# Twenty of forty later conditioning pairs projected inside the first feed-forward layer, one summing matmul a pair

## What was changed

In the input stage there are now two pairs a step (16), in the scan one pair in each of the first four steps (4), and the remaining twenty are projected inside the first feed-forward layer: the partial products after the first third of a gate unit, the sum after the first third of the following value unit. Each half of a pair now takes two of the four column groups, so a pair is 16 matmuls of 128 columns in place of 8 of 256, the copied piece is half as wide, and one matmul against a wider mask (`STK2`, 18 columns) sums both halves. Late pairs have one buffer (`ADAL`); ScalarE issues the next load when the partial products are done. The down projection waits for the late modulations before it uses the bank again.

```diff
-P_STEP = (2, 3, 4, 4, 4, 3, 4, 4)
+P_STEP = (2, 2, 2, 2, 2, 2, 2, 2)
-NG = (96 - ADA0) // 2
+NL = FC - 2
+NG = (96 - ADA0) // 2 - NL
+ADAL0 = ADA0 + 2 * NG
-G_SCAN = (2, 2, 2, 2, 2, 1, 1)
+G_SCAN = (1, 1, 1, 1, 0, 0, 0)
...
+def carries(n, i):
+    return U_STEP[n] == 2 or i != 1
...
+        ADAL = sb("ADAL", [128, 2, 1024])
...
+            def pair_partial(units, out):
+                for i in range(KC // 2):
+                    for g in range(4):
+                        k = 2 * i + g % 2
+                        m = pe.matmul(out[32 * g:32 * (g + 1), :], SCP[:, k, :], units[:, g // 2, 128 * k:128 * (k + 1)],
+                                      start=i == 0, stop=i == KC // 2 - 1, skip_group_check=True)
+                return m
...
-                for i in range(2):
-                    m = pe.matmul(out[:, 9 * i:9 * (i + 1)], EVA[:, a % 2, 128 * i:128 * (i + 1)], STK[:, :],
-                                  start=True, stop=True, skip_group_check=True)
-                m.then_inc(s_asum, 1)
+                pe.matmul(out, EVA[:, a % 2, :], STK2[:, :], start=True, stop=True, skip_group_check=True)\
+                    .then_inc(s_asum, 1)
...
-            def up_unit(n, slot, u):
+            def up_unit(n, slot, u, after_first=None):
                 pe.wait_ge(s_unit, n + 1)
                 for t in range(3):
                     pe.wait_ge(s_ev, 3 * u + t - 5)
                     up_half(slot, t, 0)
                     up_half(slot, t, 4).then_inc(s_up, 1)
+                    if t == 0 and after_first:
+                        after_first()
+
+            def late_partial(i):
+                pe.wait_ge(s_lin, 16 * (i + 1))
+                if i:
+                    pe.wait_ge(s_dev, D_F0 + 24 * (i // 2) + 2)
+                else:
+                    pe.wait_ge(s_ev, 3 * UP_F0 + 12)
+                pair_partial(ADAL, BK[6][:, TH:TH + 128]).then_inc(s_lada, 1)
+
+            def late_sum(i):
+                pe.wait_ge(s_lpart, i + 1)
+                if i:
+                    pe.wait_ge(s_lmod, i)
+                pe.matmul(BK[7][:, TH:TH + 18], EVA[:, 0, :], STK2[:, :], start=True, stop=True, skip_group_check=True)\
+                    .then_inc(s_lsum, 1)
...
-                    third_of_u(m, 0, 4)
-                    pair(a)
+                    if carries(n, i):
+                        pair(a)
+                        a += 1
                     third_of_u(m, 4, 8).then_inc(s_up, 1)
...
-                            up_unit(n0 + off, (n0 + off) % 4, u0 + up_n * (i + 1) + q)
+                            off, uu = up_n + per * i + q, up_n * (i + 1) + q
+                            late = (lambda: (late_partial, late_sum)[uu % 2](uu // 2 - 2)) if li == 0 else None
+                            up_unit(n0 + off, (n0 + off) % 4, u0 + uu, late)
...
+                    if li == 0:
+                        pe.wait_ge(s_lmod, min(2 * i + 2, NL))
...
+            def load_late(i):
+                act.dma_start(ADAL[:, :, :], wada[bass.ds(ADAL0 + 2 * i, 2), :, :].rearrange("a p n -> p a n"))\
+                    .then_inc(s_lin, 16)
+
+            def late_partial(i, more):
+                act.wait_ge(s_lada, i + 1)
+                if more:
+                    load_late(i + 1)
+                act.activation(EVA[:, 0, :], BK[6][:, TH:TH + 128], ACT.Copy).then_inc(s_lpart, 1)
+
+            def late_mod(i):
+                act.wait_ge(s_lsum, i + 1)
+                for h in range(2):
+                    u = ADAL0 + 2 * i + h
+                    m = act.activation(MOD[:, bass.ds(u, 1), :].rearrange("p a b -> p (a b)"),
+                                       BK[7][:, TH + 9 * h:TH + 9 * (h + 1)], ACT.Identity, bias=BADA[:, bass.ds(u, 1)])
+                m.then_inc(s_lmod, 1)
+
-            def ffn_rows(c, u, rows_done):
+            def ffn_rows(c, u, rows_done, late, more):
                 for i, vg in enumerate((1, 0)):
                     if vg == 0:
                         act.wait_ge(s_g2, rows_done)
                     for t in range(3):
                         act.wait_ge(s_up, 3 * (u + i) + t + 1)
                         ffn_row(c, vg, t, BK[3 * i + t], CROWS[0])
+                        if late and t == 0:
+                            if i == 0:
+                                late_partial(c - 2, more)
+                            else:
+                                late_mod(c - 2)
```

More of the change, by code:

```diff
@@ L57 @@
 ADA0 = 16
-NG = (96 - ADA0) // 2
+NL = FC - 2
+NG = (96 - ADA0) // 2 - NL
+ADAL0 = ADA0 + 2 * NG
 G_U = sum(P_STEP)
-G_SCAN = (2, 2, 2, 2, 2, 1, 1)
+G_SCAN = (1, 1, 1, 1, 0, 0, 0)
+assert sum(G_SCAN) + G_U == NG
 U_S5, U_GLU, U_UP, U_SC = 8, 16, 4, 6
@@ L117, in trunk_kernel @@
         MOD = sb("MOD", [128, 96, 9])
-        IDN = sb("IDN", [128, 128])
+        BADA = sb("BADA", [128, 96])
+        SCP = sb("SCP", [128, KC, 32])
+        EVA = sb("EVA", [128, 2, 128])
+        STK2 = sb("STK2", [128, 18])
         ONES = sb("ONES", [128, 128])
@@ L129, in trunk_kernel @@
         early = ExitStack()
+        IDN = sb("IDN", [128, 128], F32, early)
         ADA = sb("ADA", [128, 2, 2, 1024], F32, early)
-        BADA = sb("BADA", [128, 96], F32, early)
         SC = sb("SC", [128, KC, 9], F32, early)
-        SCP = sb("SCP", [128, KC, 32], F32, early)
-        EVA = sb("EVA", [128, 2, 256], F32, early)
         STK = sb("STK", [128, 9], F32, early)
@@ L201, in trunk_kernel @@
         SMP = sb("SMP", [128, 2, KC, NS])
-        PS = sb("PS", [128, 2, TH])
+        ADAL = sb("ADAL", [128, 2, 1024])
+        PS = ADAL[:, 0, 0:2 * TH].rearrange("p (a t) -> p a t", a=2)
         U0, U1 = ROWS[:, 0, :], ROWS[:, 1, :]
@@ L244, in trunk_kernel @@
         s_mod = sem("ada_pair_modulations_taken")
+        s_lin = sem("late_ada_pair_loaded")
+        s_lada = sem("late_ada_pair_partial_done")
+        s_lpart = sem("late_ada_partial_sums_taken")
+        s_lsum = sem("late_ada_pair_summed")
+        s_lmod = sem("late_modulations_taken")
         s_raw = [sem(f"raw_unit_loaded{i}") for i in range(2)]
@@ L254, in trunk_kernel @@
         s_ones = sem("masks_ready")
+        s_stk = sem("pair_stack_ready")
         s_pw = sem("power_tables_ready")
@@ L476, in _ @@
             pool.memset(EPST[:, :], EPS)
+            pool.memset(STK2[:, :], 0.0)
             pool.memset(ONES[:, :], 1.0 / D).then_inc(s_ones, 1)
@@ L653, in _ @@
         def _(pe):
+            def pair_partial(units, out):
[5 more added lines that the diff above has]
+                return m
             def ada_partial(a, out):
                 pe.wait_ge(s_adain[a % 2], 16 * (a // 2 + 1))
[L657 to L662, removed]
+                pair_partial(ADA[:, a % 2], out).then_inc(s_ada, 1)
             def ada_sum(a, out):
                 pe.wait_ge(s_apart, a + 1)
-                for i in range(2):
-                    m = pe.matmul(out[:, 9 * i:9 * (i + 1)], EVA[:, a % 2, 128 * i:128 * (i + 1)], STK[:, :],
-                                  start=True, stop=True, skip_group_check=True)
-                m.then_inc(s_asum, 1)
+                pe.matmul(out, EVA[:, a % 2, :], STK2[:, :], start=True, stop=True, skip_group_check=True)\
+                    .then_inc(s_asum, 1)
             def up_half(slot, t, k0, k1=None):
@@ L697, in first_partial @@
                     pe.wait_ge(s_fmod, f - 1)
[L698 to L704, removed]
+                pair_partial(FIRST[f], BK[6 + f % 2][:, 0:128]).then_inc(s_fprod, 1)
             def first_sum(f):
                 pe.wait_ge(s_fev, f + 1)
[L709 to L712, removed]
+                pe.matmul(BK[6 + f % 2][:, 256:274], EVA[:, f % 2, :], STK2[:, :], start=True, stop=True,
+                          skip_group_check=True).then_inc(s_ftr, 1)
             def first_u(p):
@@ L730, in _ @@
                 if p == 0:
-                    pe.wait_ge(s_cst, 16 * N_CST)
+                    pe.wait_ge(s_stk, 1)
                 first_sum(2 * p)
@@ L805, in pair @@
                     pe.wait_ge(s_mod, a - 1)
-                ada_partial(a, BK[4 + a % 2][:, 0:256])
+                ada_partial(a, BK[4 + a % 2][:, 0:128])
             def third_of_u(m, k0, k1):
@@ L835, in _ @@
                             to_tokens(0)
-                        if U_STEP[n] == 2:
-                            pair(a)
-                            a += 1
                     pe.wait_ge(s_unit, 2 + m // 3 + 1)
@@ L842, in _ @@
                     third_of_u(m, 0, 4)
-                    pair(a)
+                    if carries(n, i):
+                        pair(a)
+                        a += 1
                     third_of_u(m, 4, 8).then_inc(s_up, 1)
-                    m, a = m + 1, a + 1
+                    m += 1
                 if n == KC - 1:
@@ L943, in _ @@
                     pe.wait_ge(s_mod, a)
-                    ada_partial(a, BK[7][:, 0:256])
+                    ada_partial(a, BK[7][:, 0:128])
                 if j + 2 < KC:
@@ L957, in _ @@
```

(35 more changed lines are left out.)

## The program it belongs to

```python
mods = (jax.nn.silu(c) @ p['w_ada'] + p['b_ada']).reshape(n, DEPTH, 2, 3, D_MODEL)
for i in range(DEPTH):
    shift, scale, gate = mods[:, i, 0, 0], mods[:, i, 0, 1], mods[:, i, 0, 2]
    h = modulate(x, shift, scale)
    m = s5_mixer(h, ...) if i % 2 == 0 else short_conv_mixer(h, ...)
    x = layer_norm(ALPHA * x + gate * m, ...)
    shift, scale, gate = mods[:, i, 1, 0], mods[:, i, 1, 1], mods[:, i, 1, 2]
    h = modulate(x, shift, scale)
    f = conv_ffn(h, ...)          # up to 2 x 2816, 3-tap causal conv, gelu(gate) * value, down
    x = layer_norm(ALPHA * x + gate * f, ...)
```

## Where the time went without the edit

| what | value |
|---|---|
| time, median of 3 runs | 2495.62 us (2492.9 to 2502.27) |
| span of the profiled execution | 2496.2 us |
| mean granted TensorE clock | 0.985 |
| TensorE busy, share of the span | 96% |
| VectorE / ScalarE / GpSimd busy | 65% / 27% / 41% |
| DMA rate in the first six of 40 slices | 297, 286, 325, 235, 308, 154 GB/s |
| DMA rate in the slices after | 26 to 76 GB/s |
| chain of waits, 60 to 345 us: two longest waits for conditioning loads | 8.60 and 9.29 us |

### Profiler output for the unedited kernel

The page is one execution under the profiler, slowest core; times in us unless marked ns, Lnnn a source line. Parts: engine busy times, 40 slices in busy tenths (PEclk is TensorE's granted clock), DMA queues, the critical chain, the costliest instruction groups (busy, mean ns, idle before and its releaser), DMA issues.

```text
span 2496.2 us, 39804 instructions
## 1 busy us (share of the span) xinstructions
PE 2394.8 (96%) x16096; PEld 2297.9 (92%) x16096; DVE 1620.3 (65%) x2075; ACT 681.4 (27%) x1383; POOL 1021.5 (41%) x569
## 2 busy tenths in 40 slices
PE   7888999999999999999999999999999999999996
PEld 5777889989999999999988999998999999999994
DVE  7677943367766666666764553576766676666676
ACT  5333521154222122222224101125222221211224
POOL 5500034247444443344425533435644443434330
PEclk9898999999999999999999999999999999999998
DMA  7886941111111111111111111111111111111102
GB/s 297 286 325 235 308 154 43 35 34 60 43 51 43 51 39 41 50 51 51 43 35 40 61 50 43 51 34 35 51 51 47 47 43 51 43 51 43 43 26 76
DMA packets 79120, 197.18 MB, mean 79 GB/s; under 512 B 27376, under 2 KB 35056, under 8 KB 78832
## 3 DMA queue, kind: packets, MB, share of 16 engines
q1 hardware_dynamic: 62544, 154.13, 18.1%
q10 hardware_dynamic: 16416, 40.70, 4.7%
HBM read 175.57 MB, written 19.23 MB: 78 GB/s over the span
## 4 chain that ended last, share of the span: by engine, by line
PE 81%; DVE 7%; ACT 3%; DVEq 3%; issue 2%; DMA 2%; POOL 1%; POOLq 1%; SPq 0%; ACTq 0%
PE bank L679 16%; PE bank L681 16%; PE bank L680 16%; PE bank L997 8%; PE bank L999 7%; PE bank L998 7%; PE bank L986 1%; DVEq L2183 1%; PE bank L988 1%; PE bank L987 1%; PE bank L659 1%; PE bank L816 1%; DVE ROWS L2181 1%; PE bank L818 1%; PE bank L817 1%
## 5 line engine op out<-in xcount | busy, mean ns | idle before, releaser
L679 PE MATMUL bank<-HH,WH 128*128 128x344 f32 x2712 | 868.7, 320 | 0.0
L680 PE MATMUL bank<-HL,WH 128*128 128x344 f32 x2712 | 867.2, 320 | 0.0
L681 PE MATMUL bank<-HH,WL 128*128 128x344 f32 x2712 | 867.2, 320 | 0.0
L483 POOL TENSOR_TENSOR WH<-RAW,ZERO 128x1024 fp32r<-128x1024 f32 x178 | 368.0, 2068 | 1187.1 <-PE bank L681 532.5
L485 POOL TENSOR_TENSOR WL<-RAW,WH 128x1024 fp32r<-128x1024 f32 x178 | 505.9, 2842 | 13.9
L681 PEld LDWEIGHTS bank<-HH,WL 128*128 128x128 f32 x2712 | 510.6, 188 | 0.0
L679 PEld LDWEIGHTS bank<-HH,WH 128*128 128x128 f32 x2712 | 510.3, 188 | 0.0
L680 PEld LDWEIGHTS bank<-HL,WH 128*128 128x128 f32 x2712 | 510.2, 188 | 0.0
L2024 DVE SCALAR_TENSOR_TENSOR X<-bank,MOD,X 128x344 f32<-128x344 f32 (+1 forms) x480 | 274.0, 571 | 325.2 <-PE bank L999 240.9
L997 PE MATMUL bank<-GH,WH 128*128 128x344 f32 x1248 | 408.9, 328 | 10.3 <-DVE X L2048 8.0
L999 PE MATMUL bank<-GH,WL 128*128 128x344 f32 x1248 | 400.4, 321 | 0.0
(11 more groups left out here) (343 smaller groups left out, 2700.9 us busy)
## 6 DMA issues: line engine op xcount, KB each, us to landing
RAW<-in_wstream SPq DMA_DIRECT2D x188, 512.0 KB, 3.3
ADA<-in_wada ACTq DMA_DIRECT2D x38, 1024.0 KB, 6.6
s_pack<-PKA SPq DMA_DIRECT2D x7, 832.0 KB, 7.0
PKA<-s_pack SPq DMA_DIRECT2D x10, 512.0 KB, 4.7
XRAW<-in_xT SPq DMA_DIRECT2D x8, 516.0 KB, 15.4
X<-in_xT SPq DMA_DIRECT2D x1, 4128.0 KB, 12.2
ADA<-in_wada SPq DMA_DIRECT2D x4, 1024.0 KB, 8.3
UALL<-in_wada SPq DMA_DIRECT2D x4, 1024.0 KB, 17.5
```

The lines of the kernel that those rows point to most:

```text
L483: pool.tensor_tensor(WH[:, slot, :], RAW[:, slot % 2, :], bc(ZERO[:, :], [128, 1024]), ALU.add).then_inc(s_hi, 1)
L679: pe.matmul(o, wh, hh, start=k == 0, stop=False)
L680: pe.matmul(o, wh, hl, start=False, stop=False)
L681: m = pe.matmul(o, wl, hh, start=False, stop=k == KC - 1)
```

## Forecast, written ahead of the run

It took TensorE, loads and VectorE to limit the input stage, VectorE the scan, and TensorE (498.9 of 500 us) the feed-forward layer. -30 + 32 + 45 = +47 us gave 2542 us, between 2512 and 2566.

## Measured

Change in run time: +2.0%.

The changed kernel takes 2548.32 us (median of four runs, 2547.58 to 2549.26) against 2497.12 us for the kernel before on the same chip: a ratio of 1.0195, with a 95% interval of 1.0178 to 1.0211. It is 51 us slower. The span of its profiled execution is 2545.8 us, the mean granted TensorE clock 0.975 (0.985 before).

A forecast was written before the change was run, and what follows sets the result against it.

The forecast's parts named there:

- Late pairs on a full TensorE: First feed-forward layer: twenty moved pairs at about 1.6 us each add 32 us to a TensorE already full.
- The stand at the sum: First feed-forward layer: TensorE waits about 5 us for ScalarE's copy in each of nine chunk pairs, 45 us.
- My case for the other side: VectorE's chain shortens, ScalarE comes earlier, the sum's wait is absorbed: -45 + 32 gives 2483 us; chance of faster 0.06.
- The early gain: Input stage and scan: twelve pairs fewer save 26 us, eight fewer perhaps 4 us, together 30 us.
- The two waits for loads: Input stage: the chain's waits of 8.60 and 9.29 us for pairs' loads should mostly go.

## Review

### Why the prediction was right: the wait at the late sums and the full TensorE outweighed the early gain

The forecast was 2542 us, between 2512 and 2566; measured were 2548. The main cause of the 51 us is the new work and the new wait in the first feed-forward layer, where TensorE had been busy 498.9 of 500 us: with the twenty late pairs left out the kernel took 2480 us, 68 us less than the changed kernel's 2548, and with only the sum moved one third of a unit later it took 2513 us, 36 us less. A "pair" is two conditioning units of 128 columns, and the "sum" is the matmul that adds up its partial products; a "chunk pair" is the layer's step from one down projection to the next, and nine of them follow a down projection; a "stand" is time in which TensorE waits. The terms, one by one:

- **Late pairs on a full TensorE: forecast 32 us (1.6 us each), measured 27.** With the sum one third later nothing waits, and a chunk pair takes 71.2 us against 68.5 before: 1.35 us a pair, twenty pairs. The step was right and its size near.
- **The stand at the sum: forecast nine times 5 us, 45 us, measured nine times 2.2 us, 20 us.** The mechanism was right: TensorE works its list in order, the sum stands after the value unit's first third, and ScalarE copies its operand only after finishing the chunk before. With the sum one third earlier the stands grew to 6.0 us and the time to 2592 us; one third later they vanished. TensorE was ready for the sum 16.5 us after the start of the up unit, as forecast. The size was off because I took ScalarE's moment from the trace of before, 19.8 us after that start. In the changed kernel it came after 17.6 us, since VectorE's convolution ahead of it ran faster (below); the copy itself also took 0.3 us and not the 0.5 counted. My case for the other side, that ScalarE comes earlier and the wait goes, thus came half true.
- **Slower matmuls after the stands: not forecast, about 13 us.** Taking the stands away saved 33.6 us over nine chunk pairs, of which the stands themselves are 20.2. For the rest, the same 4502 matmuls kept TensorE busy 653.9 us with the stands and 640.5 us without. Most of it is the granted clock: it fell from 2.4 to 1.2 GHz after seven of the nine stands, whose chunk pairs took 75.2 us against 73.8 of the other two, about 10 us in all; it was 1.00 through the layer with the stands gone. The Trainium skill's page "TensorE: Matmul & The Clock Gate" (Part 1: The HAM clock gate) says that the clock is set by how busy the engine has been lately; the trace agrees in that the clock of this layer fell after stands of 2.26 us and stayed up without them.
- **A first wait: not forecast, 3.0 us.** The first late pair writes into a bank that ScalarE had not yet emptied.
- **The early gain: forecast 30 us, measured 15 in the profile** (18 us by the time without the late pairs). This step was mis-sized by a factor of two. For the input stage I had 20 us of TensorE for twelve pairs and 17.9 us of waits for their loads, and I cut these 38 us to 26 for VectorE's sake without a row that gave the cut; the scan was to give 4 us. Twelve input pairs alone were worth 14 us (2480.5 us without them, 2494.5 with them), the scan's eight nothing (2494.4 us without them), the cheaper form with its single sum about 3 us. The two waits for loads did go from the chain of waits, but TensorE waited for VectorE's constants instead: 22.1 us ahead of the constants' first product, 10.7 before; and the granted clock of the stage fell from 0.93 to 0.88. One such wait in the changed kernel's timeline, which ends as VectorE writes the constant:

```profile
109.39 0.76 DVE L1885 SCALAR_TENSOR_TENSOR PKA<-TP 128x576 f32<-128x576 f32 x1
...
110.25 1.10 PE L786 MATMUL bank<-PKA,BD 128*32 128x128 f32 x16 [6.55 <-issue]
```

  With all sixteen remaining pairs of the input stage left out as well, only 5.9 us more went, and TensorE then waited 33.0 us there.

The sum of the measured terms is -15 + 27 + 20 + 13 + 3 = 48 us, of 51; where the last 3 us lie stays open.

That the kernel got slower follows from the mechanism. That the forecast came within 6 us is luck, because its errors offset each other: the gain was 15 us too large and 16 us of slower matmuls and first wait were missing, while the stand was 25 us and the late pairs' work 5 us too large.

### What to carry to other kernels

Before work is moved from a stage with several limits into one where a single engine is full, price both ends by leaving the work out: here a pair was worth 1.2 us in the input stage (14 us for the first twelve, 5.9 us for the sixteen after them), nothing in the scan (eight left out changed the time by 0.1 us), and cost 1.35 us in the feed-forward layer even without any wait, so that moving the twenty cost 27 us and gave 15 to 18. When an engine that works in order needs a copy by another one, read from the timeline when that other engine is free, not how busy it is: ScalarE was busy a quarter of the time and yet came 2.2 us too late nine times, and putting the sum 3.8 us later was worth 36 us. And a place that is free for twelve pairs need not be free for 21: the scan took twelve for nothing and grew by 11 us with nine more, as VectorE's waits for ScalarE there grew from 1.3 to 14.4 us.

### What the runs showed of the hardware

VectorE's instructions on eight elements a partition in the convolutions took 0.2 us or about 2 us, by what GpSimd was doing. In the whole trace of the kernel before there are 184 of them: the 52 with no GpSimd instruction in flight beside them took 0.21 to 0.23 us, and of the other 132 eight took 0.22 to 0.30 us and the rest 1.67 to 2.40. In that kernel, the two of one convolution fall into GpSimd's split of a weight unit, and end with its instructions:

```profile
729.56 2.05 POOL L483 TENSOR_TENSOR WH<-RAW,ZERO 128x1024 fp32r<-128x1024 f32 x1 [0.78 <-PE bank L681]
729.78 1.85 DVE L2182 SCALAR_TENSOR_TENSOR ROWS<-STF,CWF,ROWS 128x8 f32<-128x8 f32 x1
731.69 2.39 POOL L485 TENSOR_TENSOR WL<-RAW,WH 128x1024 fp32r<-128x1024 f32 x1
731.81 2.29 DVE L2186 SCALAR_TENSOR_TENSOR ROWS<-STF,CWF,ROWS 128x8 f32<-128x8 f32 x1 [0.18 <-issue]
```

In the changed kernel the late partial products hold TensorE's up unit back, and the split that waits for that unit starts 12.9 us after the first up matmul, not 11.7. VectorE reaches the same two instructions 11.9 us after it in both kernels, and so they slip in ahead of the split:

```profile
727.50 0.21 DVE L2246 SCALAR_TENSOR_TENSOR ROWS<-STF,CWF,ROWS 128x8 f32<-128x8 f32 x1
727.90 0.23 DVE L2250 SCALAR_TENSOR_TENSOR ROWS<-STF,CWF,ROWS 128x8 f32<-128x8 f32 x1 [0.18 <-issue]
...
728.49 2.58 POOL L500 TENSOR_TENSOR WH<-RAW,ZERO 128x1024 fp32r<-128x1024 f32 x1 [2.00 <-PE bank L700]
```

That is 3.7 us less for the two ((1.85 + 2.29) - (0.21 + 0.23)), of which 2.2 us arrived at ScalarE, since VectorE's product behind them now fell beside the split and took 2.70 us in place of 1.24. Nearly half of the stand of 5 us that I had forecast went this way. The Trainium skill's page "SBUF — State Buffer" (Who interferes with whom) says that a VectorE instruction with two SBUF inputs and a GpSimd instruction that reads SBUF exclude each other for a whole instruction; the trace agrees, with 1.85 and 2.29 us beside GpSimd and 0.21 and 0.23 us without it. In all nine chunk pairs of the kernel before the two take 1.85 and 2.29 to 2.40 us, in all nine of the changed kernel 0.21 to 0.23, and with the late pairs left out they take 1.85 and 2.28 to 2.40 us again. So it is the late pairs that free them; no run took the split itself away.

TensorE's stands of about 2.26 us were followed by a stretch at 1.2 GHz in seven of nine cases. With the sum one third earlier the nine stands of 6.0 us all had such a stretch, and the clock of the layer was 0.95. The narrow matmuls of the pairs did not bring it: with the sum one third later, the granted clock was 1.00 through the same layer.
